# A decoder layer with 32 experts: order of the last weight requests, the residual on TensorE, and the signals of the last scatter

### Which function is being tuned?

```python
def moe_ffn(x, w_router, b_router, w1, b1, w2, b2):
    ...
    for e in range(N_EXPERTS):
        hidden = xt @ w1[e] + b1[e]
        gate = jnp.minimum(hidden[:, :D_EXPERT], SWIGLU_LIMIT)
        lin = jnp.clip(hidden[:, D_EXPERT:], -SWIGLU_LIMIT, SWIGLU_LIMIT)
        act = gate * jax.nn.sigmoid(SWIGLU_ALPHA * gate) * (lin + 1.0)
        out = out + comb[:, e:e + 1] * (act @ w2[e] + b2[e])
    ...
        ffn = moe_ffn(h, w_router[l], b_router[l], w1[l], b1[l], w2[l], b2[l])
        h = layer_norm(DEEPNORM_ALPHA * h + ffn, ln2_g[l], ln2_b[l])
```

### What was edited?

SyncE requests the two halves of w2 of expert 30 behind w1 of expert 30 and not ahead of it; experts 30 and 31 both start their second layer when both halves of the activations are turned, and take the rows of w2 in order. A scaled identity is made on VectorE ahead of the experts, and behind expert 1 TensorE adds alpha times h to the sums with four products. Each of the last four scatter products waits for the half row of ys that it reads and signals by itself. The moments and the normalization read the sums in PSUM; the four adds on VectorE are gone.

```diff
--- before.py
+++ after.py
@@ -293,6 +293,7 @@
 
         ident = consts[:, C_ID:C_ID + P]
         ones = consts[:, C_ONES:C_ONES + P]
+        alpha_i = consts[:, C_LVL:C_LVL + P]
         inv512 = consts[:, C_I512:C_I512 + 1].broadcast_to([P, P])
         inv128 = consts[:, C_I128:C_I128 + 1].broadcast_to([P, P])
 
@@ -325,7 +326,7 @@
                  "bsd bnorm bsilu wT_ready vn_ready oT_ready st_ready osq rms_sd oa_ready ssc_ready pexp pnorm "
                  "pt_ready oc_ready mx_ready h1T_ready top_ready texp comb_ready mask_ready combT_ready "
                  "combT_filled counts_ready mixer_done pg_ready pw_ready gathered xt_ready pt_filled ptw_ready w1_used g_clamped "
-                 "sig_ready swish_ready act_ready turned actT_ready y_filled ys_ready all_scattered "
+                 "sig_ready swish_ready act_ready turned actT_ready y_filled ys_ready all_scattered scaled_ident "
                  "x_pg x_gathered x_xt x_hidden x_clamped x_sig x_swish x_act x_turned x_actT x_weights x_ptw x_y x_ys "
                  "z_chosen z_gathered z_in z_clamped z_sig z_swish z_act z_turned z_actT z_y z_ys").split()
         sm = {n: sem(n) for n in names}
@@ -453,8 +454,7 @@
                 for j in range(W1C):
                     sp.wait_ge(sm["w1_used"], 4 * (e - 1) + j + 1)
                     load_w1(e, j)
-                n = e if e == NE - 1 else e + 1
-                if e != NE - 2:
+                for n in {NE - 2: [e], NE - 1: [e]}.get(e, [e + 1] if e < NE - 3 else []):
                     sp.wait_ge(sm["y_filled"], n - 1)
                     for q in range(2):
                         load_w2(n, q)
@@ -535,7 +535,7 @@
                 act.wait_ge(sm["shift_ready"], ST * k + t + 1)
                 for q in range(2):
                     v = h[:, t, 512 * q:512 * q + 512]
-                    A(v, v, ACT.Identity, bias=shift[:, t:t + 1], scale=rstd[:, t:t + 1]).then_inc(sm["normed"], 1)
+                    A(v, acc[t][q] if k == 2 else v, ACT.Identity, bias=shift[:, t:t + 1], scale=rstd[:, t:t + 1]).then_inc(sm["normed"], 1)
 
             for t in range(ST):
                 layer_norm(0, t)
@@ -866,7 +866,7 @@
 
             def moments(k, t, source):
                 for q in range(2):
-                    v = h[:, t, 512 * q:512 * q + 512]
+                    v = acc[t][q] if k == 2 else h[:, t, 512 * q:512 * q + 512]
                     source(v, q)
                     V.bn_stats(stats[:, t, q, :], v).then_inc(dve_step, 1)
                     n_dve[0] += 1
@@ -1235,6 +1235,7 @@
             for t in range(ST):
                 combine(t)
             dve.sem_inc(sm["comb_ready"], 1)
+            V.tensor_scalar(alpha_i, ident, ALPHA, None, ALU.mult).then_inc(sm["scaled_ident"], 1)
             choose_extra(0)
             dve.br("dve_experts")
             for e in range(NE):
@@ -1259,8 +1260,7 @@
                 dve.br(f"dve_done{e}")
                 nc.switch_bb(f"dve_done{e}", parent=entry)
             for t in range(ST):
-                dve.wait_ge(sm["all_scattered"], t + 1)
-                moments(2, t, lambda v, q: link(V.scalar_tensor_tensor(v, v, ALPHA, acc[t][q][:, :], ALU.mult, ALU.add)))
+                moments(2, t, lambda v, q: dve.wait_ge(sm["all_scattered"], 2 * t + q + 1))
             for t in range(ST):
                 gain(2, t)
 
@@ -1561,14 +1561,12 @@
                         ins = mm(bank_[:, k * P:(k + 1) * P], lhsT=h[:, t, c:c + P], rhs=pg[:, t, :], start=t == 0, stop=t == ST - 1)
                 ins.then_inc(sm["gathered"], 1)
 
-            def scatter(p, t, last=False):
+            def scatter(p, t):
                 if t == 0:
                     pe.wait_ge(sm["ys_ready"], 4 * p + 4)
                     pe.wait_ge(sm["ptw_ready"], p + 1)
                 for k in range(2):
-                    ins = mm(acc[t][k][:, :], lhsT=ptw[p % 2][:, t, :], rhs=ys[p % 2][:, 512 * k:512 * k + 512], start=False, stop=last, skip_group_check=True)
-                if last:
-                    ins.then_inc(sm["all_scattered"], 1)
+                    mm(acc[t][k][:, :], lhsT=ptw[p % 2][:, t, :], rhs=ys[p % 2][:, 512 * k:512 * k + 512], start=False, stop=False, skip_group_check=True)
 
             def first_layer(e, tokens, width):
                 groups, cols = P // width, 8 * width
@@ -1716,9 +1714,9 @@
                     ins.then_inc(sm["z_turned"], 1)
                 elif e:
                     pe.wait_ge(sm["ys_ready"], 2 * e)
-                if e == NE - 1:
+                if e >= NE - 2:
                     pe.wait_ge(sm["actT_ready"], 2 * e + 2)
-                for n in second_layer(e, SLOTS, range(8) if e == NE - 1 else (0, 1, 4, 5, 2, 3, 6, 7)):
+                for n in second_layer(e, SLOTS, range(8) if e >= NE - 2 else (0, 1, 4, 5, 2, 3, 6, 7)):
                     if n == 0 or n == 4:
                         if n and wide:
                             pe.wait_ge(sm["xt_ready"], min(2 * p + 3 + par, NE))
@@ -1760,8 +1758,18 @@
                 expert(e, False)
                 pe.br(f"pe_done{e}")
                 nc.switch_bb(f"pe_done{e}", parent=entry)
-            for t in range(ST):
-                scatter(NE // 2 - 1, t, last=True)
+                if e == 1:
+                    pe.wait_ge(sm["scaled_ident"], 1)
+                    for t in range(ST):
+                        for k in range(2):
+                            mm(acc[t][k][:, :], lhsT=alpha_i, rhs=h[:, t, 512 * k:512 * k + 512], start=False, stop=False, skip_group_check=True)
+            p = NE // 2 - 1
+            pe.wait_ge(sm["ptw_ready"], p + 1)
+            for t in range(ST):
+                for k in range(2):
+                    pe.wait_ge(sm["ys_ready"], 4 * p + 3 + k)
+                    mm(acc[t][k][:, :], lhsT=ptw[p % 2][:, t, :], rhs=ys[p % 2][:, 512 * k:512 * k + 512], start=False, stop=True,
+                       skip_group_check=True).then_inc(sm["all_scattered"], 1)
 
 
 # ---- launch: the host only lays the inputs out ----
```

### What did one profiled run look like?

One profiled execution on the slowest core, in us unless ns is written; L12 is line 12 of the kernel. 1 busy time (PEld: TensorE's weight loads), 2 busy tenths in 40 slices (PEclk: granted clock), 3 DMA queues, 4 the chain that ended last, 5 costly groups with the idle time before them and its releaser, 6 DMA issues.

```text
span 1461.0 us, 17409 instructions
## 1 busy us (share of the span) xinstructions
PE 1307.1 (89%) x7280; PEld 688.6 (47%) x7280; DVE 431.5 (30%) x976; ACT 277.1 (19%) x493; POOL 134.1 (9%) x36
## 2 busy tenths in 40 slices
PE   3987898999989998888888999988999997999985
PEld 3986897878443433333233444334444334434321
DVE  5589688535341210120101012110102110102104
ACT  4354225450110110111001011101101101101102
POOL 2046474300300000000000000000000000000000
PEclk9998999899999999999999899998989998999998
DMA  8564233165667999999999979999777999799992
GB/s 266 124 144 123 86 95 109 39 189 180 258 227 315 418 418 417 416 417 418 418 416 416 414 294 420 417 419 413 309 279 287 418 416 413 262 402 418 417 420 91
DMA packets 113032, 453.44 MB, mean 310 GB/s; under 512 B 14456, under 2 KB 42360, under 8 KB 79512
## 3 DMA queue, kind: packets, MB, share of 16 engines
q1 hardware_dynamic: 112920, 451.94, 79.4%
HBM read 449.31 MB, written 2.62 MB: 309 GB/s over the span
## 4 chain that ended last, share of the span: by engine, by line
PE 58%; DMA 27%; DVE 9%; issue 3%; POOL 2%; ACT 2%; DVEq 0%; ACTq 0%; POOLq 0%
DMA w1s<-w_dram 27%; PE bank L1584 16%; PE bank L1596 8%; PE bank L1661 4%; PE bank L1501 3%; PE bank L1307 2%; PE bank L1308 2%; PE bank L1309 2%; PE bank L1668 2%; PE bank L1509 2%; PE bank L1561 2%; PE bank L1643 2%; PE bank L1402 1%; PE bank L1273 1%; POOL w_lo L341 1%
## 5 line engine op out<-in xcount | busy, mean ns | idle before, releaser
L1584 PE MATMUL bank<-w1s,arena 128*64 128x512 f32 x1792 | 400.9, 597 | 50.7 <-DMA w1s<-w_dram 50.6
L1584 PEld LDWEIGHTS bank<-w1s,arena 128*64 128x64 f32 x1792 | 125.1, 138 | 311.5 <-issue 218.9
L1211 DVE TENSOR_SCALAR arena<-bank 128x256 f32<-128x256 f32 x64 | 24.2, 420 | 838.1 <-PE bank L1584 664.6
L1307 PE MATMUL bank<-hT_hi,w_hi 128*128 128x256 f32 x416 | 123.9, 298 | 10.1 <-POOL w_lo L341 8.0
L795 ACT ACTIVATE arena<-arena 128x256 f32<-128x256 f32 x64 | 23.9, 416 | 548.0 <-DVE arena L1211 548.0
L341 POOL TENSOR_TENSOR w_lo<-raw_w,w_hi 128x2048 fp32r<-128x2048 f32 x21 | 106.9, 5096 | 164.8 <-ACT w_hi L517 164.8
L1308 PE MATMUL bank<-hT_lo,w_hi 128*128 128x256 f32 x416 | 120.5, 290 | 0.0
L1309 PE MATMUL bank<-hT_hi,w_lo 128*128 128x256 f32 x416 | 120.3, 289 | 0.0
L1596 PE MATMUL bank<-w2s,arena 128*64 128x512 f32 x512 | 116.4, 608 | 0.0
L1596 PE MATMUL bank<-gh,arena 128*64 128x512 f32 x512 | 114.1, 596 | 0.5 <-issue 0.5
L1307 PEld LDWEIGHTS bank<-hT_hi,w_hi 128*128 128x128 f32 x416 | 83.4, 201 | 12.9 <-POOL w_lo L341 8.9
(11 more groups left out here) (260 smaller groups left out, 1218.2 us busy)
## 6 DMA issues: line engine op xcount, KB each, us to landing
w1s<-w_dram SPq DMA_DIRECT2D x128, 2048.0 KB, 22.2
w2s<-w_dram SPq DMA_DIRECT2D x32, 2048.0 KB, 19.8
gh<-w_dram SPq DMA_DIRECT2D x32, 2048.0 KB, 18.9
raw_w<-w_in_dram SPq DMA_DIRECT2D x24, 1024.0 KB, 5.0
w1s<-wo_dram SPq DMA_DIRECT2D x2, 2048.0 KB, 15.1
lngb<-lnp_dram SPq DMA_DIRECT2D x3, 1024.0 KB, 5.9
raw_w<-w_in_dram SPq DMA_DIRECT2D x8, 256.0 KB, 4.3
w1s<-wb_dram SPq DMA_DIRECT2D x1, 2048.0 KB, 7.6
```

The source lines that it names most:

```text
L1307: mm(o, lhsT=hi[:, k, j], rhs=hT_hi[:, k, :], start=k == 0, stop=False)
L1584: ins = mm(o, lhsT=tokens(2 * j + k), rhs=w1s[:, s, 2048 * k + c:2048 * k + c + cols], start=False, stop=j == W1C - 1 and k == 1, skip_gro ...
```

### How fast was the old version?

| | |
|---|---|
| time, median of 3 runs | 1460.4 us (1456.02 to 1464.47) |
| profiled execution, own time | 1462.94 us |
| its span | 1461.0 us |
| busy: PE, DVE, ACT, POOL | 89%, 30%, 19%, 9% |
| chain that ended last: PE, DMA, DVE | 58%, 27%, 9% |
| idle time of PE before L1584 (first layer) | 50.7 us, 50.6 of it by w1s |
| first layer L1584 on PE | 400.9 us |
| HBM read | 449.31 MB |

### What did the forecast say?

At the end the DMA stream binds first, then the engines' latency. 1460.4 - 4.1 (request order) - 3.8 (behind the second layer) + 0.2 (residual) = 1452.7 us; predicted 1452.6 us, range 1448.5 to 1456.5.

### Did it help?

The edit hardly moved the run time (-0.49%).

| | before | changed |
|---|---|---|
| median | 1463.27 us, 12 runs, 1456.02 to 4561.48 | 1455.03 us, 12 runs, 1449.5 to 1464.2 |
| ratio to before | 1 | 0.9951, 95% interval 0.9933 to 0.9969 |
| profiled execution, own time | 1462.94 us | 1450.17 us |
| its span | 1461.0 us | 1448.2 us |
| idle time of PE before the first layer, by w1s | 50.6 us | 46.2 us |

The kernel got faster by 0.49%, 7.2 us of 1463.27 us, with 4.5 to 9.8 us by the interval. The ratio compares fast runs alone, so the one execution of the kernel before that took 4561.48 us is in its median but not in the ratio, and the median of the other eleven is 1462.07 us. The two profiled spans differ by 12.8 us, more than the medians do; the text comes back to that.

A forecast was written before the change was run, and what follows sets the result against it.

The forecast's parts named there:

- within 0.5%: Whole kernel: the outcome class of a time within 0.5% of the kernel before, chance 0.40.
- the one that was given 0.57: Whole kernel: the outcome class of faster by over 0.5%, chance 0.57; the predicted gain was 0.53%.
- expert 30's tiles come two tile times earlier: End of the DMA stream: with w2 no longer ahead, all four first-layer tiles land about two tile times earlier.
- its first layer ends 4.6 us earlier: PE at expert 30: the first layer ends near 1400.7 us, 4.6 us earlier than before.
- a wait for both activation halves gives back 0.5 us: PE ahead of expert 30's second layer: waiting for both activation halves costs about 0.5 us of the gain.
- expert 31 moves up whole: PE at expert 31: its last tiles land before PE wants them, so its work moves up whole, 4.1 us.
- Its estimate of 1391.5 us: End of the DMA stream: estimated landing of expert 30's first-layer tiles after the exchange of requests.
- The strongest objection: DMA stream: exchange moves no bytes, expert 31's tiles come no earlier; part of the way to about 1461 us, no separate chance.
- 0 to 0.3 us: PE behind expert 1: cost counted for the residual's four products of 3.7 us, as PE waits for tiles from expert 3 on.
- 2.5 us for the adds: VectorE behind the last scatter: four adds of 0.6 to 0.7 us go, saving 2.5 us.
- 1.3 us for the signals: Behind the last second layer: the first half row no longer waits for the second's copy and product, saving 1.3 us.
- The fear that statistics would run slower from PSUM: VectorE at the end: statistics read from PSUM slower; part of the way to about 1461 us, no separate size or chance.

### Why the time fell by half a per cent, and why the prediction held

The forecast was 1452.6 us, 7.8 us under the 1460.4 us that the kernel before had in its first three runs; the range was 1448.5 to 1456.5 us. The median was 1455.03 us, inside the range. The kernel before measured 1462.07 us this time (the median of eleven executions, one of 4561.48 us left out), so 1.7 us of the 2.4 us between forecast and median lie in the starting point. The ratio 0.9951 is 7.2 us (4.5 to 9.8). That is 0.49%, so the outcome fell just on the side (within 0.5%) that was given a chance of 0.40, and not on the one that was given 0.57; the interval reaches over the bound. The main cause of the outcome is two savings at the end of the kernel that add up: 3.94 us because PE no longer waits for expert 30's first-layer tiles, and 4.06 us because less stands between the last expert's second layer and the layer norm's gain. With the old request order and the old start of expert 30's second layer put back the kernel was 4.1 us faster than the kernel before (0.3 to 7.9). With only these two changed it was, in two sets of runs, 1.6 us faster (a gain of 6.1 to a loss of 2.9, not told apart from no change) and 3.5 us faster (0.6 to 6.4), and its two traces show 3.94 and 3.95 us, the saving whole.

**The order of requests.** The prediction said that expert 30's tiles come two tile times earlier if w2 no longer stands ahead of them, that its first layer ends 4.6 us earlier, that a wait for both activation halves gives back 0.5 us, and that expert 31 moves up whole. Measured from expert 30's bias products, with which PE starts an expert, the first layer ended after 14.27 us (1381.63 to 1395.90) and not 18.79 us (1386.43 to 1405.22), 4.52 us less. Of that 3.9 us were waits for w1s; the rest is that four separate blocks of products took 14.55 us and one block took 13.90. With the wait for both halves taken away again the stretch from there to expert 31's second layer was 0.58 us shorter. 4.52 less 0.58 is 3.94 us, against 4.1 forecast. Expert 31 moved up whole: its first layer took 13.93 us without a wait. The tiles came as the prediction had them. Its estimate of 1391.5 us for expert 30's last tile is 5.1 us behind that expert's bias products before; in the changed kernel the tile landed at 1386.5 us, 4.9 us behind them, and in the kernel before at 1401.6 us, 15.2 us behind them. The two halves of w2, now requested behind the tiles, landed at 1391.7 and 1396.8 us, so the stream delivered in the order of the requests. This order of landing agrees with the Trainium skill, DMA: Bandwidth & Descriptors, section "Queues, rings and completion order", which says that on each DMA engine descriptors are consumed in ring order.

**The bytes.** The strongest objection was that the exchange moves no bytes, so the stream ends when it did and the gain is lost at expert 31. The stream did end when it did: its last weights landed 45.3 us behind expert 30's bias products before (1431.7 us) and 45.1 us in the changed kernel (1426.8 us). The gain was not lost, as the stream was ahead of PE at its end. Before, the halves of expert 31's w2 landed at 1426.7 and 1431.7 us, and PE came to them at 1434.30 and 1437.76 us, 7.6 and 6.0 us later. In the changed kernel they landed at 1421.8 and 1426.8 us and PE came to them at 1425.56 and 1429.01 us, 3.8 and 2.3 us later. The closest call was expert 31's last first-layer tile, which landed at 1416.6 us, 1.2 us before PE took it at 1417.87 us; the prediction had said one to two microseconds. Busy time by stretch in the changed kernel (columns: us, PE, PEld, DVE, ACT and POOL busy with counts, granted clock, DMA share, GB/s) shows the stream tapering off between 1424 and 1426 us:

```profile
1422.00:1424.00 2.00, 1.85 (x6) 0.55 (x4) 1.97 (x6) 0.80 (x3) 0.00 (x0) 1.00 0.97 385
1424.00:1426.00 2.00, 0.88 (x4) 0.43 (x6) 0.51 (x2) 0.72 (x2) 0.00 (x0) 1.00 0.31 127
```

Before, the stream tapered off between 1430 and 1432 us, with that layer's start at 1434.30 us:

```profile
1430.00:1432.00 2.00, 2.00 (x6) 0.68 (x4) 1.68 (x5) 0.75 (x2) 0.00 (x0) 1.00 0.16 66
```

By an estimate from these rows about 1.2 us of slack is left: if PE came to expert 31 earlier by more than that, it would wait for a tile again.

**The residual on TensorE.** The prediction priced its four products at 3.7 us and counted 0 to 0.3 us, since they stand where the queue holds work and PE waits for tiles some experts later. They took 3.70 us. From expert 1 to expert 8 the traces with them took 199.67 to 200.21 us and those without 199.91 to 200.52 us, so nothing of the 3.7 us shows. They are absorbed where the prediction said, from expert 3 on: with them PE took 3.73 us longer from expert 1 to 2 and 3.99 us less from expert 3 to 5, where its waits for tiles fell from 4.4 to 1.1 us (the kernel with the old request order against the kernel before). From expert 8 to 30 the traces spread by 4.1 us for reasons that are not known, so a cost of a microsecond there is not excluded. That the place is what makes them free was shown by moving them behind expert 30, where no wait for weights follows: the stretch from expert 30 to expert 31's second layer grew by 3.76 us.

**Behind the second layer.** The prediction had 2.5 us for the adds and 1.3 us for the signals, 3.8 us; the stage shrank by 4.06 us. With the last products waiting for a whole row and signalling once for each tile of tokens, 1.21 us came back, so waits and signals for each half row are 1.21 us and the adds 2.85 us. The adds are the term that was sized low, by 0.35 us. The four stand at 0.70, 0.60, 0.61 and 0.60 us in the chain, 2.51 us. With them the gaps of 0.02 us between an add and its statistics went, and two statistics in a row took 1.31 us, where one by one they had taken 0.69 and 0.70. The prediction also took 1444.71 us for the start of the statistics; it is the start of the first add, and the sum does not rest on it. The two terms missed in opposite directions, 4.1 us for 3.94 and 3.8 us for 4.06, so the sum of 7.9 us came nearer to the measured 8.0 than its terms did. The fear that statistics would run slower from PSUM did not come true: the operation took 694 ns in the median on either source.

**What made the measured number smaller than the trace.** The stages that the change touches say 8.0 us, the ratio of the timed runs 7.2 us; its interval holds both. The start of the kernel is the reason why nothing finer can be read from times: PE reached expert 1 at 456.25 to 464.43 us in eight traces, a spread as large as the whole gain, in kernels whose code up to there differs by nothing or by one small VectorE operation. The 12.8 us between the two profiled spans are 8.0 us of change and 4.8 us of that variation. Of the 4.8 us, 3.2 lie ahead of the bias products of expert 0 and are not explained here. The other 1.6 us lie between experts 0 and 1, and PE's granted clock was different there. The 32 products of expert 0's second layer took 9.92 us in the kernel before and 8.31 us in the changed one (timeline, the two kernels in this order):

```profile
451.34 9.92 PE L1596 MATMUL bank<-w2s,arena 128*64 128x512 f32 x32
448.11 8.31 PE L1594 MATMUL bank<-w2s,arena 128*64 128x512 f32 x32
```

Granted were 0.71 of full speed from 451.34 to 461.26 us in the former and 0.85 from 448.11 to 456.42 us in the latter, with PE busy all through both, so the clock stood for part of each stretch at the lower of its two levels, 1.2 GHz. At full clock the same number of products of that form took 7.09 us for experts 30 and 31.

### What carries over to other kernels?

Where a queue is saturated, as this one was at its end, its order is a lever by itself: put what is needed first in front, and check that what moved back still lands ahead of its user. Work may be laid on the engine that looks busiest if it stands ahead of a stretch in which that engine waits; the same work behind the last wait cost its full length here. A gain of half a per cent under a run-to-run spread of one per cent is found by cutting the span at landmarks and comparing the stage, not the whole.

### What did the runs show of the hardware?

VectorE's statistics over 128x512 in float32 took as long from PSUM as from SBUF. All instructions of that line in the changed kernel (duration in ns: least, median, most; first and last start in us; form):

```profile
L871 DVE BATCH_NORM_STATS2 small<-h x8: 675/694/695, 4.4 to 395.5; 128x6 f32<-128x512 f32 x8
L871 DVE BATCH_NORM_STATS2 small<-bank x4: 678/694/700, 1434.5 to 1437.6; 128x6 f32<-128x512 f32 x4
```

ScalarE's normalization was a little faster from PSUM, 774 against 807 ns:

```profile
L538 ACT ACTIVATE h<-h,small x8: 797/807/814, 8.0 to 398.2; 128x512 f32<-128x512 f32 x8
L538 ACT ACTIVATE h<-bank,small x4: 769/774/778, 1437.1 to 1440.0; 128x512 f32<-128x512 f32 x4
```

The Trainium skill, VectorE: DVE Perf Modes, section "The TRN2 errata — SBUF-src ops pay a fixed extra latency per instruction", gives VectorE a fixed 120 cycles from PSUM and 58 from SBUF, and ScalarE 172 from PSUM and 224 from SBUF. By an estimate from those figures at the page's clocks of 0.96 and 1.2 GHz, VectorE would be 65 ns slower from PSUM and ScalarE 43 ns faster. For ScalarE the trace agrees, with 33 ns; for VectorE's statistics it does not, with 0 ns, and here the measurement decides.

SyncE took 6.84 us to issue the last two requests at 1396.42 us in the changed kernel; the second alone, at 1396.93 us, took 6.33 us, with five earlier requests not yet landed. The two requests at 1358.74 us in the kernel before took 0.92 us together. PE did not wait for the late ones.
